# Index scores between the gated pieces, with the convolution ahead of the threshold search

**Profile.** How to read it: one execution, slowest core, us unless ns; L and a number is a source line. 1 busy time by engine, 2 the same in 40 slices (tenths; PEclk the granted TensorE clock), 3 DMA queues, 4 the chain that set the end, 5 groups by cost and what they waited for, 6 DMA issues and landing times.

```text
span 1038.8 us, 11317 instructions
## 1 busy us (share of the span) xinstructions
PE 930.8 (90%) x3900; PEld 514.4 (50%) x3900; DVE 694.0 (67%) x1598; ACT 372.5 (36%) x830; POOL 85.4 (8%) x90
## 2 busy tenths in 40 slices
PE   3999999936899999999998899697598789999998
PEld 2866666713243444666643334353366555445432
DVE  5309987999896765888878889966487565432111
ACT  6310101102666656889700000122765364221000
POOL 0211010000541000000000000001011101310000
PEclk9999999877999999999999899788699789999999
DMA  8363020200662302001030000005012102320211
GB/s 291 108 188 62 1 81 3 83 0 1 203 210 83 112 34 84 26 22 61 0 102 21 21 20 12 0 1 210 21 52 61 31 11 62 104 100 31 71 62 42
DMA packets 35314, 69.82 MB, mean 67 GB/s; under 512 B 9609, under 2 KB 11953, under 8 KB 35249
## 3 DMA queue, kind: packets, MB, share of 16 engines
q1 hardware_dynamic: 28089, 43.93, 13.0%
q0 software_dynamic: 7168, 25.17, 7.4%
HBM read 58.46 MB, written 11.11 MB: 67 GB/s over the span
## 4 chain that ended last, share of the span: by engine, by line
PE 72%; DVE 21%; ACT 3%; issue 3%; DMA 1%; SPq 1%; DVEq 0%; ACTq 0%
PE ps L491 67%; DVE ctmp L1267 8%; PE ps L494 4%; DVE ct L1241 1%; DMA xn<-in_x_prompt 1%; DVE pv L1469 1%; ACT PTs L942 1%; ACT uT L1120 1%; DVE LB L1470 1%; DVE mcum L1395 0%; DVE zN L1493 0%; ACT relu L1058 0%; DVE pv L1435 0%; DVE uT L1675 0%; ACT sqj L955 0%
## 5 line engine op out<-in xcount | busy, mean ns | idle before, releaser
L491 PE MATMUL ps<-xT,W 128*128 128x344 f32 x960 | 283.8, 458 | 0.0
L491 PEld LDWEIGHTS ps<-xT,W 128*128 128x128 f32 x960 | 184.0, 193 | 97.6 <-issue 5.6
L491 PE MATMUL ps<-W,xT 128*128 128x512 f32 (+3 forms) x576 | 214.7, 531 | 1.2 <-ACT relu L1058 1.2
L1267 DVE SCALAR_TENSOR_TENSOR ctmp<-uT,chw,ctmp 128x1024 f32<-128x1024 f32 x116 | 152.0, 1310 | 4.1
L491 PEld LDWEIGHTS ps<-W,xT 128*128 128x128 f32 (+1 forms) x576 | 94.9, 185 | 113.7 <-issue 113.3
L1088 ACT ACTIVATE sgj<-SC,candn 128x1024 bf16<-128x1024 f32 (+3 forms) x128 | 114.5, 897 | 8.8 <-DVE candn L1373 6.6
L942 ACT ACTIVATE PTs<-ps 128x512 f32<-128x512 f32 (+3 forms) x96 | 43.1, 484 | 125.7 <-PE ps L494 125.7
L1706 DVE TENSOR_TENSOR ps<-ps,TP 128x256 f32<-128x256 f32 (+1 forms) x64 | 26.4, 412 | 71.2 <-PE ps L491 70.8
L1133 ACT ACTIVATE nsq<-ps 128x512 f32<-128x512 f32 (+1 forms) x18 | 10.7, 596 | 164.5 <-DVE nss L1482 120.9
L491 PE MATMUL ps<-kiT,qz 128*128 128x512 f32 (+3 forms) x160 | 61.7, 530 | 7.6 <-ACT relu L1058 6.5
L494 PE MATMUL ps<-Cc,Pm 128*128 128x128 f32 x288 | 46.6, 303 | 17.7 <-ACT PTs L942 17.5
(11 more groups left out here) (308 smaller groups left out, 1046.4 us busy)
## 6 DMA issues: line engine op xcount, KB each, us to landing
W<-in_w_in SPq DMA_DIRECT2D x8, 2048.0 KB, 8.7
xn<-in_x_prompt SPq DMA_DIRECT2D x8, 512.0 KB, 8.2
W<-in_w_out SPq DMA_DIRECT2D x1, 4096.0 KB, 13.3
resid<-in_x_prompt SPq DMA_DIRECT2D x16, 256.0 KB
out<-resid SPq DMA_DIRECT2D x16, 256.0 KB
out<-V SPq DMA_DIRECT2D x8, 256.0 KB
out<-zN SPq DMA_DIRECT2D x8, 256.0 KB, 2.0
bias_rows<-tprow SPq DMA_DIRECT2D x1, 1536.0 KB
```

The costliest lines, as they stand in the source:

```text
L491: return nc.tensor.matmul(out, lhsT, rhs, start=start, stop=stop)
L1267: ins = vec.scalar_tensor_tensor(conv[:, c, :] if j == CW - 1 else acc_, src, chw[:, c, j:j + 1], acc_, ALU.mult, ALU.add)
```

**Old kernel.**

| what | value |
|---|---|
| median of 3 | 1039.91 us |
| the profiled execution: its own time, its span | 1040.58 us, 1038.8 us |
| PE busy | 930.8 us (90%) |
| VectorE busy | 694.0 us (67%) |
| ScalarE busy | 372.5 us (36%) |
| chain that ended last | PE 72%, VectorE 21% |
| granted clock of TensorE, mean | 0.946 |

**Task.**

```python
z = rms_norm(x) @ w_in        # q, k, v, gate_a, qi, ki, wi, glu_a, glu_b, gate_c
u = glu_a * sigmoid(glu_b)
# index: keep the 256 best causal keys of each query
s = einsum('thd,ld->thl', qi, ki) * 64 ** -0.5
score = einsum('th,thl->tl', wi * 8 ** -0.5, relu(s))
idx = top_k(where(k_pos <= q_pos, score, -inf), 256)
attn = softmax(q . k[idx] + rel_bias) @ v[idx]      # 8 heads of 64
conv = silu(layer_norm(depthwise_conv(u, width 31) + dw_b))
y = x + concat(attn * silu(gate_a), conv * silu(gate_c)) @ w_out
```

**Modification.** The group order becomes kw, qi, glub, glua, v, ... The index scores are cut into 40 chunks of up to 512 keys, each for two heads, whose matmuls read 64 partitions each; the chunks are spread over the 24 gated pieces, which now use two PSUM banks instead of four. VectorE multiplies the gate straight out of PSUM instead of GpSimd from a copy. 42 of the 124 taps are put between the pieces, from the seventh piece on; the other 82 follow the last piece, still ahead of the search. ScalarE takes 17 projection tiles out of PSUM before the first round of the search. The cached groups 0 and 1 go behind the last two query pieces, and the others between the gated pieces.

```diff
-ORDER = ["kw", "glub", "glua", "qi", "v", "ga", "gc", "k", "q"]
+ORDER = ["kw", "qi", "glub", "glua", "v", "ga", "gc", "k", "q"]
...
-    relu = sb("relu", [P, 2, 1024], F32, rV)
+    relu = sb("relu", [P, 4, 512], F32, rV)
...
-    INDEX_STEPS = [(i, h) for i in range(2, NT) for h in range(H)]
+    CHUNKS = [(i, hp, a) for i in range(2, NT) for hp in range(H // 2) for a in range(0, (i + 1) * P, 512)]
...
+    GLU = [(g, m) for c in range(4) for g in ("glub", "glua") for m in range(3 * c, 3 * c + 3)]
+    CACHED_SLOT = [2 * n - 3 for n in range(8)]
+
+    def chunks_in(s):
+
+        return range(s * len(CHUNKS) // len(GLU), (s + 1) * len(CHUNKS) // len(GLU))
+
+    TAPS_IN = [0] * 6 + [1] * 6 + [3] * 12
+    TAPS_EARLY = 124
+    EVACUATED_EARLY = 17
...
     def evacuated_after(r):
 
-        return min(len(DURING_SEARCH), (r + 1) * 33 // 32)
+        return min(len(DURING_SEARCH), EVACUATED_EARLY + r + 1)
... TensorE
+        def index_scores(n):
+
+            i, hp, a = CHUNKS[n]
...
+            for e in range(2):
+                begin(("ix", n, e), f"b{2 + 2 * (n % 2) + e}")
+            for e in range(2):
+                r = slice(64 * e, 64 * e + 64)
+                mm(pt(("ix", n, e))[:, 0:width(n)], qiT[r, hp, i * P:(i + 1) * P], kiT[r, a:a + width(n)]).then_inc(plan.fill_sem(("ix", n, e)), 1)
...
+        for s, (g, m) in enumerate(GLU):
+            transposed(g, m, 2)
+            for n in chunks_in(s):
+                index_scores(n)
+            if s in CACHED_SLOT:
+                cached(CACHED_SLOT.index(s))
+            if s % 6 == 1 and s > 6:
+                last_rows(s // 6 - 1)
... ScalarE
+        while ev < EVACUATED_EARLY:
+            evacuate(*DURING_SEARCH[ev])
+            ev += 1
         for r in range(BITS + 1):
             act.wait_ge(cand_ready, r + 1)
... VectorE
+        def gated(m):
...
+            vec.tensor_tensor(d, z[:, 0:n], d, ALU.mult).then_inc(plan.drain_sem(("zt", "glua", m)), 1)
...
+        for s, (g, m) in enumerate(GLU):
+            if g == "glua":
+                gated(m)
+            for n in chunks_in(s):
+                weighted(n)
+            if s + 1 in CACHED_SLOT:
+                cached_turn(CACHED_SLOT.index(s + 1))
+            taps(sum(TAPS_IN[:s]), sum(TAPS_IN[:s + 1]))
...
+        taps(sum(TAPS_IN), TAPS_EARLY)
... GpSimd
-            pool.tensor_tensor(d, d, glua_r[:, m % 2, 0:n], ALU.mult).then_inc(u_done, 1)
```

More of the change, by code:

```diff
@@ L189, in build @@
     qiT = sb("qiT", [P, 4, SEQ], F32, rQI)
-    glua_r = sb("glua_r", [P, 2, 512], F32, rV + 12288)
     gaT = sb("gaT", [P, 4, SEQ], F32, rQI)
@@ L201, in build @@
     kiS = sb("kiS", [NB, HD], F32, rGC + 16128)
-    ctmp = sb("ctmp", [P, 2, SEQ], F32, rGC)
+    ctmp = sb("ctmp", [P, 2, SEQ], F32, rTP)
     gcT = sb("gcT", [P, 4, SEQ], F32, rGC)
@@ L224, in build @@
     nsq = sb("nsq", [P, 512], F32, rKV + 4096)
-    ulast = sb("ulast", [CW - 1, 512], F32, rKV)
-    unew = sb("unew", [NB, 512], F32, rKV + 4096)
+    ulast = sb("ulast", [CW - 1, 512], F32, rKV + 4096)
     xs = sb("xs", [NB, D], F32, rKV)
@@ L261, in build @@
     rQZ = region(4 * P * 4)
-    qz = sb("qz", [P, 2, 2, P], F32, rQZ)
+    unew = sb("unew", [NB, 512], F32, rQZ)
     resid = [sb("resid0", [P, 512], F32, rQZ), sb("resid1", [P, 512], F32, rKV + 6144)]
@@ L380, in build @@
     sd_in = sem("sd_in")
-    qz_ready = sem("qz_ready")
     relu_used = sem("relu_used")
@@ L389, in build @@
     uzero_done = sem("uzero_done")
-    last_rows_read = sem("last_rows_read")
     un_out = sem("un_out")
-    u_done = sem("u_done")
     taps_done = sem("taps_done")
@@ L399, in build @@
     made = {n: sem(n) for n in (
-        "equals_counted", "chosen_counted", "rank_selectors", "cache_rows", "own_key_flags", "key_bias", "decode_u", "decode_conv", "own_logit",
+        "equals_counted", "chosen_counted", "rank_selectors", "cache_rows", "own_key_flags", "key_bias", "decode_u_rows", "decode_u", "decode_conv", "own_logit",
         "logits", "logit_max", "logits_exp", "probs", "probs_cleared", "own_value", "row_masked", "row_scales", "keys_used")}
@@ L434, in build, with width @@
     STEPS = [(i, h) for i in range(NT - 1, -1, -1) for h in range(H)]
-    INDEX_STEPS = [(i, h) for i in range(2, NT) for h in range(H)]
+    CHUNKS = [(i, hp, a) for i in range(2, NT) for hp in range(H // 2) for a in range(0, (i + 1) * P, 512)]
+    def width(n):
+        i, hp, a = CHUNKS[n]
+        return min(512, (i + 1) * P - a)
+    GLU = [(g, m) for c in range(4) for g in ("glub", "glua") for m in range(3 * c, 3 * c + 3)]
[5 more added lines that the diff above has]
+    EVACUATED_EARLY = 17
     DURING_SEARCH = [("v", m) for m in range(9)] + [("ga", m) for m in range(PIECES)] + [("gc", m) for m in range(PIECES)]
@@ L458, in build @@
     Y_ADD = [Y_FROM + (8 * u + 7) // Y_RATE + 1 for u in range(YEARLY)]
-    def cached_before(n):
-        return min(8, (n + 1) // 5)
     def evacuated_after(r):
-        return min(len(DURING_SEARCH), (r + 1) * 33 // 32)
+        return min(len(DURING_SEARCH), EVACUATED_EARLY + r + 1)
     def zn_stored(n):
@@ L531, in natural, with transposed @@
             last.then_inc(plan.fill_sem(("z", g, t)), 1)
-        def transposed(g, m):
+        def transposed(g, m, banks=4):
             gi = ORDER.index(g)
@@ L537, in transposed @@
             c, a = m // 3, m % 3 * THIRD
-            o = begin(("zt", g, m), f"b{ring[0] % 4}")
+            o = begin(("zt", g, m), f"b{ring[0] % banks}")
             ring[0] += 1
@@ L570, in last_rows @@
         def last_rows(c):
[L571 to L581, removed]
+            for m in range(3 * c, 3 * c + 3):
+                wait(*plan.drained(("zt", "glua", m)))
+            o = begin(("cp", c), "b7")
+            tr(o[0:CW - 1, 0:P], uT[:, c, SEQ:SEQ + CW - 1]).then_inc(plan.fill_sem(("cp", c)), 1)
         def index_operands():
@@ L600, in own_score @@
             mm(o[:, 0:1], selnew[:, :], sn[:, 8:9]).then_inc(plan.fill_sem("sn"), 1)
[L602 to L617, removed]
         def weigh(n):
@@ L627, in cached @@
             wait(qb_ready, 1)
-            o = begin(("ds", n), f"b{4 + n % 2}")
+            o = begin(("ds", n), "b6")
             for g in range(4):
@@ L635, in cached @@
                               db == 0, db == 1)
-                last.then_inc(ct_used, 1)
-            nc.tensor.matmul(ps[0:1, 6, 0:1], ident[0:1, 0:1], ident[0:1, 0:1], start=True, stop=True) \
-                .then_inc(plan.fill_sem(("ds", n)), 1)
+                last.then_inc(ct_used if g < 3 else plan.fill_sem(("ds", n)), 1)
             if n >= 1:
@@ L643, in cached @@
                 weigh(7)
[L646 to L658, removed]
+        def index_scores(n):
+            i, hp, a = CHUNKS[n]
+            for m in range(PIECES):
+                wait(*plan.drained(("zt", "qi", m)))
+            for t in range(i + 1):
+                wait(*plan.drained(("kt", t)))
+            for e in range(2):
[3 more added lines that the diff above has]
+                mm(pt(("ix", n, e))[:, 0:width(n)], qiT[r, hp, i * P:(i + 1) * P], kiT[r, a:a + width(n)]).then_inc(plan.fill_sem(("ix", n, e)), 1)
+        for j, m in enumerate(QI_PIECES):
+            transposed("qi", m)
+            if j == 4:
+                back_to_rows("qi")
+            if j == 6:
+                index_operands()
+            if j == 9:
+                own_score()
+            if j >= 10:
+                cached(j - 10)
+        for s, (g, m) in enumerate(GLU):
[6 more added lines that the diff above has]
+                last_rows(s // 6 - 1)
+        last_rows(3)
+        wait(made["decode_u"], 1)
+        o = begin("urow", "b7")
+        for c in range(4):
+            last = tr(o[0:NB, c * P:(c + 1) * P], sT[:, 1, c, :])
+        last.then_inc(plan.fill_sem("urow"), 1)
         for t in range(NT + 1):
@@ L997, in piece_out @@
             copy(dst, pt(tag)[:, 0:n], tag, func=func)
[L999 to L1016, removed]
         def scores_out(n):
@@ L1026, in cached_out @@
             act.wait_ge(*plan.full(("ds", n)))
+            act.wait_ge(ct_used, 3 * (n + 1))
             if n >= 2:
@@ L1035, in cached_out @@
                 scores_out(7)
[L1037 to L1048, removed]
@@ L1049, in _ @@
-        for n in range(4):
-            index_query(n)
-        act.wait_ge(tp_out, 16)
[L1052 to L1063, removed]
+        for j, m in enumerate(QI_PIECES):
+            a, n = piece_rows(m)
+            if j == 5:
+                sample_row("qi", ACT.Copy)
+            piece_out("qi", m, qiT[:, m // 3, a:a + n], sx, ACT.Copy)
+            if j >= 10:
+                cached_out(j - 10)
@@ new lines, in index_relu, with last_rows_out @@
+        def index_relu(n):
+            for e in range(2):
+                tag = ("ix", n, e)
+                u = 2 * n + e
+                act.wait_ge(*plan.full(tag))
+                if u >= 4:
+                    act.wait_ge(relu_used, u - 3)
```

(99 more changed lines are left out.)

**Effect.** The edit cost 3.4% of the run time.

The changed kernel takes 1071.59 us (median of 4, 1065.41 to 1077.2) against 1037.66 us of the kernel before (median of 4, 1035.29 to 1056.24): ratio 1.034, 95% interval 1.026 to 1.042, slower. The profiled execution took 1077.2 us (span 1075.1 us; before 1038.8 us).

The account below looks back on a forecast made before the run. The prediction took TensorE and VectorE to set the pace in turn: search 55 us later, 21 us given back, about 5 us for TensorE's idling and restart, so 39 us more: 1079 us, range 1060 to 1098.

Parts of the forecast that it names:

- The mechanism: Ahead of the search: taps moved behind all index queries delay it 55 us; 21 us come back as TensorE's wait goes.
- the start of the search: End of the taps: VectorE, allowed to tap from near 167 us, lets the search begin at about 402 us instead of 347.
- the rounds: Search: 32 undelayed passes at 4.58 us take 147 us instead of 168, as ScalarE no longer waits for v tiles.
- a stretch that was held constant: Search's end before the change: last round ends at 515 us, counts end at 549 us; forecast as unchanged.
- 222 us of work: VectorE from near 167 us: 124 taps (163 us), weighting 39, cached-key transposes 15, gating 5.
- 13 us of waits: VectorE between the taps' start and the search: about 13 us of slack in slots that TensorE bounds.
- its price of 1.31 us for a tap: VectorE's convolution ahead of the search: 124 taps at 1.31 us each, 163 us.
- Both engines reach the search together: Ahead of the search: TensorE, owing nine v tiles and eight more pieces, arrives at nearly the same time as VectorE.
- The index scores as pairs: TensorE's index scores: 61.7 us run as pairs of 64-row tiles, in about 38 us.
- the term of 5 us for TensorE's restart at the lower clock: TensorE after the search: it idles some 60 us, then restarts at the lower clock, costing about 5 us.
- Everything behind the search is unchanged: All stages after the search: the forecast gave them no difference in time.
- The forecast's way to the other side: Taps overlap the gated pieces so well that the search starts at 380 us: 1055 us; chance of within 2% 0.10.

**Why the prediction was right.**

The prediction said 1079 us (1060 to 1098), 39 us slower than before; the kernel took 1071.59 us, 33.9 us slower than before. The mechanism held, but the sum came so close in part by luck, as errors in its terms cancelled: in the profiled executions the start of the search was 4 us more than forecast, the rounds gave back 1 us less, and a stretch that was held constant gave 6.9 us.

**The main cause** is that VectorE stands idle while TensorE makes the index queries, which the change puts first. Its 124 taps need gated values, so they begin at 179 us instead of 79 us, and the search can't start before the last one, at 407 us instead of 348 us. The 100 us come out as 59 us because other work of VectorE moved ahead of the first tap: between it and the search VectorE is busy 204 us instead of 239 us, and idle 24 us instead of 30 us. With the first block's 31 taps run under the query pieces, on other data, and the number of tiles taken out ahead of the search matched to it (11 instead of 17), the kernel took 1042.24 us, 0.999 (0.995 to 1.003) of the time before: the whole loss was gone.

**The start of the search** was forecast for 402 us and came at 407.2 us. The prediction had TensorE end the first six gated pieces, with their index chunks and cached groups, near 167 us and VectorE then owe 222 us of work and 13 us of waits. TensorE ended them at 166.1 us. VectorE's first tap came only at 178.8 us, since weighting (held up until 172.7 us) and four transposes of cached keys stand ahead of it in VectorE's order; both were in the sum. From 166.1 us to the search VectorE was busy 210.5 us and idle 30.5 us, so the work was put 11 us too high (its price of 1.31 us for a tap held the gaps between them too) and the idle time 17 us too low: 22 us of it were waits for other engines, most of them for the scores that ScalarE puts through the relu. The two errors left 6 us. The start before the change was taken as 347 us and was 348.2 us.

**Both engines reach the search together**, as forecast: ScalarE began on the 17th projection tile that it takes out ahead of the search at 402.5 us, VectorE's last tap started at 405.6 us. With the 82 taps behind the last gated piece left out, the kernel took 1066.54 us, only 5 us less; with no tile taken out ahead of the search and all taps in place, the search still started at 405.6 us; with both changes together it started at 302.2 us, and the kernel took 998.9 us.

**The index scores as pairs** were put at 38 us of TensorE's time, and took 34.9 us instead of 61.7 us. The saving helps TensorE to have its 17th tile ready by 402.5 us, but gains nothing beyond that: the taps hold the search back until 407 us, and TensorE then waits 70.5 us for the first of the counts that end the search.

**The quicker rounds** were forecast at 147 us instead of 168 and measured 146.7 us instead of 166.7 us. With no tile taken out early, and TensorE standing 80.9 us in front of the search with four tiles ready, they were 147 us too; with the 82 taps gone as well, and so no such lead, they were 168 us. The lead of four tiles is what the pace comes from.

**What was mis-sized** is the stretch behind the rounds. Two running counts of VectorE end the search, and TensorE has a small matmul behind the first. The prediction took the 549 us that it read for the end of the last count (which starts at 549.2 us and ends at 550.4 us) for the search's own length, and held that stretch constant. But in 12 us of it, from 535 to 547 us, the first count lay ready and TensorE, still at four row tiles of k, did not take it (VectorE made one tile's norm meanwhile and idled 6.9 us). With TensorE ahead the stretch from the rounds to the end of the last count shrank from 35.5 to 28.6 us. Against that, the term of 5 us for TensorE's restart at the lower clock isn't borne out: with TensorE kept at full clock up to that point, by taking no tiles early, what followed took 491.9 us against 492.6 us. "Everything behind the search is unchanged" was off by 4.2 us of span (488.4 to 492.6 us), for which no cause was found. TensorE's busy time there rose by as much, from 435.4 to 439.5 us with the same count of matmuls, and it was 438.9 us with no tile taken out early; executions of the same changed kernel lie up to 12 us apart, and the profiled one is the longest of them.

**The forecast's way to the other side**, a search that starts at 380 us, did not come; by the forecast's own terms it would have given 1057 us rather than the 1055 us stated, still within 2%.

**What to carry to other kernels.**

Before a stage is reordered to save time on the busiest engine, list what each engine can start, and when: here a saving of 27 us on one group of matmuls (16 us of busy time in all) on an engine busy 90% of the span went unused, because the new order kept another engine's 124 taps, some 160 us of work, from starting for 100 us. Where several conditions stand in front of a serial stage, removing one shows only the distance to the next (5 us here); remove both to see what each holds (73 us). Do not count scattered idle time as room for more work: 82 operations of 1.3 us (107 us), put in blocks of nine or ten into a stage with 30 us of VectorE's idle time, cost 100 us. Whether a finer spread would have filled more is not shown.

**What the runs showed of the hardware.**

TensorE's granted clock follows its idleness closely: with TensorE without work from 504 to 574 us the clock was 0.52 in this stretch, near the lower of its two levels (1.2 of 2.4 GHz), and it was 1.00 from 407 to 504 us, where it was full. The Trainium skill, "TensorE: Matmul & The Clock Gate", section "What's actually happening", says that the lower clock is the default state and that activity releases it; by that rule the clock rises again once TensorE is at work, and the trace agrees: 0.61 from 550 to 600 us, in which TensorE began again at 574 us, and 0.90 from 600 to 700 us. With no tile taken out ahead of the search TensorE stood still earlier, the fall came there (0.65 from 300 to 400 us), and the clock was 1.00 from 500 to 600 us. The unexpected part is how little the later fall cost: the part behind the last count differed by 0.7 us between the two.

Executions of the same changed kernel fall into two groups that differ in this clock: at a mean of 0.914 they took 1076.76 and 1077.2 us, at 0.921 they took 1065.41 and 1066.41 us. What sets one or the other is not shown.
